# Moving the attention-gate projection of the next superblock to the end of the current one

**Profile.** The page is one execution under the profiler, slowest core; times in us unless marked ns, Lnnn a source line. Parts: engine busy times, 40 slices in busy tenths (PEclk is TensorE's granted clock), DMA queues, the critical chain, the costliest instruction groups (busy, mean ns, idle before and its releaser), DMA issues.

```text
span 1070.6 us, 16657 instructions; the slowest of 8 cores (1062.5 to 1070.6 us)
## 1 busy us (share of the span) xinstructions
PE 774.8 (72%) x5758; PEld 523.4 (49%) x5758; DVE 524.7 (49%) x1033; ACT 525.9 (49%) x922; POOL 59.5 (6%) x69
## 2 busy tenths in 40 slices
PE   0001176979898858888887688898978688878886
PEld 0001064646575636465654465655646365646563
DVE  0010044646557456556463557464645574655646
ACT  0000074556473656473656373756556536557362
POOL 4004001100000100000001000000001000000000
PEclk9999998989899869889898689898989688989989
DMA  5159997435310964020229570000006803101001
GB/s 64 33 120 139 226 167 117 58 47 75 40 21 1 135 103 80 1 80 8 72 48 204 83 174 5 1 2 1 2 1 90 127 16 64 41 1 40 1 40 40
DMA packets 62753, 68.67 MB, mean 64 GB/s; under 512 B 3504, under 2 KB 52816, under 8 KB 62672
## 3 DMA queue, kind: packets, MB, share of 16 engines
q0 software_dynamic: 54432, 44.57, 30.2%
q1 hardware_dynamic: 8240, 23.04, 6.4%
HBM read 103.78 MB, written 8.39 MB: 105 GB/s over the span
## 4 chain that ended last, share of the span: by engine, by line
PE 42%; ACT 20%; DVE 11%; issue 11%; DMA 9%; another core or an unknown queue 6%; POOL 1%; ACTq 0%; DVEq 0%; SPq 0%; POOLq 0%
PE ps L642 11%; PE ps L491 10%; ACT sb_PT L576 7%; PE ps L465 6%; DMA sb_wst<-w_ada 4%; PE ps L424 3%; DVE sb_ya L609 3%; ACT L576 2%; PE ps L448 2%; DVE sb_ssv L543 2%; ACT L523 2%; PE ps L410 2%; DVE sb_rden L595 2%; DMA sb_gate_bc<-bs 1%
## 5 line engine op out<-in xcount | busy, mean ns | idle before, releaser
L491 PE MATMUL ps<-sb_hT,sb_Win 128*128 128x256 bf16 x1728 | 203.8, 275 | 0.0
L491 PEld LDWEIGHTS ps<-sb_hT,sb_Win 128*128 128x128 bf16 x1728 | 170.5, 99 | 30.2 <-issue 3.5
L410 PE MATMUL ps<-sb_identb,sb_xr 128*128 128x128 bf16 x352 | 48.2, 261 | 123.3 <-DVE sb_xr L398 63.4
L642 PE MATMUL ps<-sb_Wout,sb_yT 128*128 128x512 bf16 x576 | 134.8, 387 | 3.1 <-DVE sb_yT L632 2.8
L576 ACT ACTIVATE sb_PT<-ps,sb_kmask 128x512 bf16<-128x512 f32 x216 | 132.6, 684 | 7.7 <-PE ps L571 7.3
L410 PEld LDWEIGHTS ps<-sb_identb,sb_xr 128*128 128x128 bf16 x352 | 29.0, 110 | 141.2 <-issue 138.5
L601 ACT ACTIVATE sb_rden<-sb_rden 128x512 f32<-128x512 f32 x36 | 22.7, 631 | 150.1 <-DVE sb_rden L595 150.1
L609 DVE TENSOR_TENSOR sb_ya<-ps,sb_rden 64x256 f32<-64x256 f32 x144 | 60.8, 422 | 59.1 <-ACT sb_rden L602 55.8
L642 PEld LDWEIGHTS ps<-sb_Wout,sb_yT 128*128 128x128 bf16 x576 | 56.0, 99 | 68.0 <-issue 13.3
L440 DVE SCALAR_TENSOR_TENSOR sb_Kpad<-ps,sb_kg,sb_tk 64x256 bf16<-64x256 f32 (+1 forms) x104 | 46.0, 442 | 79.5 <-ACT sb_tk L435 73.8
L568 PE MATMUL ps<-sb_Ec,sb_identb 128*128 128x512 bf16 x216 | 82.5, 382 | 3.0 <-DVE sb_ya L609 3.0
(11 more groups left out here) (79 smaller groups left out, 1158.3 us busy)
## 6 DMA issues: line engine op xcount, KB each, us to landing
sb_Win<-w_in POOLq DMA_DIRECT2D x20, 1024.0 KB, 12.2
sb_wst<-w_ada POOLq DMA_DIRECT2D x24, 512.0 KB, 6.7
sb_xres<-xin SPq DMA_DIRECT2D x20, 512.0 KB, 10.6
sb_Wout<-w_out POOLq DMA_DIRECT2D x8, 1024.0 KB, 13.9
out<-sb_xres SPq DMA_DIRECT2D x16, 512.0 KB, 2.7
sb_Wkv<-w_in POOLq DMA_DIRECT2D x4, 512.0 KB, 8.7
sb_xh<-xin SPq DMA_DIRECT2D x4, 512.0 KB, 10.7
sb_gate_bc<-bada_gate SPq DMA_DIRECT2D x2, 512.0 KB, 5.4
```

The lines of the kernel that those rows point to most:

```text
L410: pe(lambda i=i, c=c: nc.tensor.transpose(pab[:, i * 128:(i + 1) * 128], xr[i][:, c * 128:(c + 1) * 128], identb[:]), [xr_tt[i], const_tt] ...
L491: pe(lambda kc=kc, jj=jj: nc.tensor.matmul(pg[:, jj * 256:(jj + 1) * 256], lhsT=Win[:, kc, col0 + jj * 128:col0 + (jj + 1) * 128], rhs=H[: ...
L642: pe(lambda c=c, hf=hf, po=po: nc.tensor.matmul(po, lhsT=yT[i][:, c, :], rhs=Wout[:, c, hf * 512:(hf + 1) * 512], start=(c == 0), stop=(c ...
```

**Old kernel.**

- median of 3 runs: 1073.92 us (1073.56 to 1074.38)
- the profiled execution, its own time: 1071.65 us
- its span, slowest core: 1070.6 us (cores from 1062.5)
- TensorE matmul busy: 774.8 us, 72%
- VectorE busy: 524.7 us, 49%
- ScalarE busy: 525.9 us, 49%
- chain that ended last, by engine: PE 42%, ACT 20%, DVE 11%, issue 11%, DMA 9%

**Computes.**

```python
for l in range(DEPTH):
    ada = silu(c) @ w_ada[l] + b_ada[l]
    shift, scale, gate = split(ada, 3)
    h = rms(x) * norm_gain[l]
    h = h * (1.0 + scale) + shift
    q, k, v, g_attn, u, v_gm, g_gm = split(h @ w_in[l])      # 512,128,128,512,512,512,512
    attn = windowed_gqa(q, k, v, ...)        # QK-norm, ALiBi, +-128 tokens, a sink per head
    gm = chunked_gmlp(u, v_gm, w_s[l], b_s[l])
    y = concat([attn * silu(g_attn), gm * silu(g_gm)])
    x = x + gate * (y @ w_out[l])
```

**Patch.**

`stage_ga` becomes a function beside `stage_q`, with the matmuls and the Silu as they were. For a superblock whose q was computed ahead, it no longer runs at the start of `p2`; it is called for both halves at the end of the `p2` before, behind the q-norm. Only the very first superblock still computes it at its start.

```diff
+    def stage_ga(l, hb, jp):
+        H = hT[hb]
+        Htt = hT_tt[hb]
+        col0 = SEC["ga"][0] + jp * 256
+        pg, pg_tt = alloc_R()
+        for jj in range(2):
+            for kc in range(8):
+                pe(lambda kc=kc, jj=jj: nc.tensor.matmul(
+                    pg[:, jj * 256:(jj + 1) * 256], lhsT=Win[:, kc, col0 + jj * 128:col0 + (jj + 1) * 128],
+                    rhs=H[:, kc, :], start=(kc == 0), stop=(kc == 7)),
+                   [Wsec_tt["ga"], Htt[kc]], [pg_tt], signal=(jj == 1 and kc == 7))
+        act(lambda: nc.scalar.activation(out=sg[:, 2 * jp:2 * jp + 2, :],
+                                         in_=pg.rearrange("p (a b) -> p a b", a=2), func=AF.Silu),
+            [], [sg_tt[jp]], preads=[pg_tt])
...
-        def stage_ga(jp):
-            proj_pair("ga", jp, lambda pg, pg_tt: act(
-                lambda: nc.scalar.activation(out=sg[:, 2 * jp:2 * jp + 2, :],
-                                             in_=pg.rearrange("p (a b) -> p a b", a=2), func=AF.Silu),
-                [], [sg_tt[jp]], preads=[pg_tt]))
...
         hook("q")
-        stage_ga(0)
-        stage_ga(1)
+        if not q_pre:
+            stage_ga(l, hb, 0)
+            stage_ga(l, hb, 1)
         hook("ga")
...
         if next_q is not None:
             stage_qnorm()
+            next_ga()
         hook("out")
...
                 if s + 1 < nsb:
                     next_q = (lambda s=s: stage_q(l, (s + 1) % 2))
+                    next_ga = (lambda s=s: (stage_ga(l, (s + 1) % 2, 0), stage_ga(l, (s + 1) % 2, 1)))
                 elif not last_layer:
                     next_q = (lambda nl_=nl_: stage_q(nl_, 0))
+                    next_ga = (lambda nl_=nl_: (stage_ga(nl_, 0, 0), stage_ga(nl_, 0, 1)))
                 else:
                     next_q = None
+                    next_ga = None
```

More of the change, by code:

```diff
@@ L473, in stage_q, with p2 @@
                 [const_tt], [qraw_tt[jp]], preads=[pq_tt])
-    def p2(t, l, blocks, hb, early, filler, hooks, tick=None, q_pre=False, next_q=None):
+    def stage_ga(l, hb, jp):
[12 more added lines that the diff above has]
+            [], [sg_tt[jp]], preads=[pg_tt])
+    def p2(t, l, blocks, hb, early, filler, hooks, tick=None, q_pre=False, next_q=None, next_ga=None):
         H = hT[hb]
@@ L789, in build_program @@
                     next_q = (lambda s=s: stage_q(l, (s + 1) % 2))
+                    next_ga = (lambda s=s: (stage_ga(l, (s + 1) % 2, 0), stage_ga(l, (s + 1) % 2, 1)))
                 elif not last_layer:
                     next_q = (lambda nl_=nl_: stage_q(nl_, 0))
+                    next_ga = (lambda nl_=nl_: (stage_ga(nl_, 0, 0), stage_ga(nl_, 0, 1)))
                 else:
                     next_q = None
-                p2(t, l, sbs[s], s % 2, early, filler, hooks, tick=tick, q_pre=q_pre[0], next_q=next_q)
+                    next_ga = None
+                p2(t, l, sbs[s], s % 2, early, filler, hooks, tick=tick, q_pre=q_pre[0], next_q=next_q,
+                   next_ga=next_ga)
                 q_pre[0] = next_q is not None
```

**Predicted.** The prediction took ScalarE, nearly full from 509 to about 526 us, to set the chain: 17 x 2 x 1.283 = 43.6 us of added loads gave 1117.5 us; with 1 to 5 us of slack it expected 1116 us, range 1107 to 1125.

**After the run.** The kernel now needs 5.2% more time.

The changed kernel takes 1129.09 us (median of 10) against 1073.3 us for the kernel before, measured beside it: a ratio of 1.0518, interval 1.0507 to 1.0529, so about 56 us slower. The prediction had the direction; its 1116 us and its range up to 1125 us are too low. The profiled execution took 1127.72 us with a span of 1126.6 us, 56.0 us more than the span of before.

The account below looks back on a forecast made before the run.

Parts of the forecast that it names:

- TensorE's order stays and only ScalarE's changes: At the superblock transition: gate projections already follow the q-norm matmuls, nothing is computed twice; only ScalarE's order moves.
- each transition pays two loads, 2.57 us, in full: ScalarE behind q-norm: six table loads per superblock in place of four, passing straight into the chain, 43.6 us over 17 transitions.
- 1 to 5 us of slack: Some transitions, each layer's last superblock and the first layer's waiting for ada weights, absorb 1 to 5 us in all.
- a longer hole right behind ScalarE's full stretch: TensorE around 526 to 531 us might stay longer at half clock, seen at 0.51, adding time; no size given.
- the case for no slowdown: Earlier sg evacuation frees banks, TensorE's waits absorb the loads, kernel stays near 1073 us; within 0.2% given 0.02.

**Why the prediction was right in its mechanism and too low in its size.**

The main cause of the 5.2% loss (1129.1 us where 1116 were forecast) is two more ScalarE table loads in each of 17 superblock transitions, on a chain that ScalarE sets; they account for 45.7 of the 56 us. Moving the gate's two Silu ahead of the next blocks' norm splits three Silu in a row, and ScalarE must go back to the Ln/Exp table and again to Silu's: 106 loads in the superblocks instead of 72, at 1283 ns each. With the two loads forced by a tiny extra Silu and nothing moved, the kernel was 5.47% slower (interval 5.1 to 5.8); with the move kept but the loads gone (a straight line on VectorE in place of Ln and Exp of that norm) it took 1067.4 us, its control without the move 1068.7 us and the kernel before 1069.2 us.

- That TensorE's order stays and only ScalarE's changes: right; move and control agree within 0.13%.
- That each transition pays two loads, 2.57 us, in full: right, a little low. The trace shows 2.66 to 2.97 us, 45.7 us in sum where 43.6 were counted. Beside the two loads themselves (2.57 us) about 0.1 us went where neighbouring operations had overlapped before.
- That 1 to 5 us of slack would absorb part: wrong. No transition paid less than 2.66 us, the four whose norm covers one block and not two, and the first ones with the second layer's ada weights in the background, included: ScalarE works without a break through that stretch, and less work in it is no slack.
- That a longer hole right behind ScalarE's full stretch might hold TensorE longer at its half clock: named, but given no price, and that is the step that failed. The cost came elsewhere: the output projection, 30 us behind the loads, ran partly at 1.2 GHz in 7 of 17 superblocks instead of 2, at 1.6 us each, +8.3 us in all, most of the 13 us by which the forecast was too low. The idle stretch ahead of it was no longer than before (2.2 us). With that stretch filled by matmuls of constants the clock stayed at 1.00 and the loss fell to 4.5%, 7 us less by the ratios and 10 by the medians. Why the clock falls behind that stretch in some superblocks and not in others stays open. A further 4.3 us (2.6 on the average of eight cores) lie in the transposes and the k and v projections, where the clock was low before already; with the loads alone they do not show (0.1 us), and their cause stays open.
- That earlier freed banks could absorb the loads, the case for no slowdown: it did not happen. TensorE's waits for banks that the softmax's Exp (PT) still read rose from 38.2 to 47.1 us, and 16.9 us of waits came new ahead of the u projection, whose bank the Silu of the gMLP gate now frees later.

The Trainium skill, page "ScalarE: Activation LUTs", section "What ACT_TABLE_LOAD costs", gives 1283 ns for a load and about 1380 ns of drain on top, 2.66 us for every switch. The load agrees to the nanosecond; the drain does not show here, where two switches together lengthened the stretch by 2.67 us, 1.33 each. The measurement decides: by the page's figure the loads would have cost 17 x 2 x 2.66 = 90 us (an estimate from that page). The rule to batch activations by set, which the Trainium skill gives on the same page in the section "Table sets: the hidden batching unit", is what the change broke, as the 106 loads instead of 72 show.

**What to carry to other kernels.**

Before moving an activation, write down ScalarE's sequence of functions by table on both sides of the move and count the switches; where ScalarE is full, each costs its load in full, here 1.33 us. When a chain gets longer, look at every later idle stretch of TensorE behind which the granted clock already falls now and then: here a delay elsewhere changed how often it fell, from 2 to 7 of 17 superblocks. A control with the same work taken out of both kernels tells a move from its side effects.

**What the runs showed of the hardware that was not expected.**

An idle stretch of the same length, 2.2 us, was followed by the full clock in some superblocks and by the half clock in others, with the same instructions on the same core: the output step took 4.14 us in one and 5.75 us in the next. The number of such slow steps rose both with 2.67 us more of ScalarE work per superblock (from 2 to 7 of 17) and with 0.70 us less (to 8 of 17): taking Ln and Exp of the next norm off ScalarE, with nothing moved, gave no gain (1068.65 against 1069.19 us). The squares need no load of their own behind a Silu or behind an Exp: none of these traces has a table load at them.
